# A mixture-of-experts layer: the last expert's rows added from on-chip memory instead of through device memory

### What does this kernel compute?

```
idx = top 2 experts of each token (within its best group)
gate = w_sel / sum(w_sel)                        # two weights per token
h = silu(xblk @ w_gate[e]) * (xblk @ w_up[e])    # expert e, its block of tokens
yb = h @ w_down[e]
y = zeros.at[token].add(yb * gate)               # every token: two rows, weighted and added
out = layer_norm(ALPHA * x1 + y)
```

### Which lines change?

- The last expert's rows don't go to `y_rows` any more. They stay on chip as two float32r tiles, already weighted: `last_y[0]` (ACT) and `last_y[1]` (DVE, the rest). A matrix of zeros and ones, `at_token`, says which slot belongs to which token. In combine PE adds, for every tile and half, two float32r products of `at_token` with `last_y`.
- `y_rows` must hold zeros where the last expert's rows would be. POOL sets a tile to zero at the stage's start and scatters it once, after `gather(4)` and `scatter(0)`.
- The weight of each slot of the last expert is fetched: POOL stores the gates to a new array `share_d` (two DMAs of 1024 separate numbers), waits for them, and gathers `share` (one number a slot). This stands on POOL between `scatter(27)` and `scatter(28)`, behind a wait for the gates.
- For that, DVE makes the gates earlier, in four parts, each put between `low_w(e+1, ., 0)` and `times_up(e)` of experts 27 to 30. The chain `over` (now eight instructions) moves from the stage's end to between `body(30)` and `times_up(31)`.
- The rows of tiles 0 and 1 are loaded by SP at the end of the experts' stage, into places of weights no longer needed; combine loads the other six tiles.
- Combine: four accumulator tiles instead of two, `scale` moved ahead of the former tile's `norm`, the root's table loaded by an extra small root ahead of the first `diag`, first and last tile joined in halves, the last result written and stored in halves, no unneeded products in combine (three in the overflow stage's empty branch instead).

The diff, cut:

```diff
+def load_rows(eng, k, t, landed):
+    for n, y in enumerate(rows_of(k, t)):
+        eng.dma_start(y, k.y_rows[n * T + t * P:n * T + (t + 1) * P, :]).then_inc(landed, 16)
...
# experts, sync
+                for b in range(2):
+                    sp.wait_ge(y_out[b], ROWS_OUT[b])
+                sp.wait_ge(rows_cleared, 16)
+                sp.wait_ge(used[1], E + 1)
+                for t in range(ROWS_AHEAD):
+                    load_rows(sp, k, t, k.y_in[t])
...
# experts, gpsimd
                 pool.sem_inc(y_free, 2)
+                nc.gpsimd.memset(nought, 0.0).then_inc(cleared, 1)
+                nc.gpsimd.memset(share[:, :], 0.0).then_inc(cleared, 1)
                 for e in range(2, E):
                     pool.wait_ge(x_turned, e + 1)
                     gather(pool, k, e, e % 2)
                     if e >= 4:
                         scatter(e - 4)
-                for e in range(E - 4, E):
+                    if e == 4:
+                        pool.wait_ge(cleared, 2)
+                        pool.indirect_dma_start(k.y_rows, bass.IndirectOffsetOnAxis(ap=k.slot_row[:, E - 1:E], axis=0), nought, None,
+                                                bounds_check=2 * T - 1, oob_is_err=False).then_inc(rows_cleared, 16)
+                pool.wait_ge(shared, 2)
+                for n in range(2):
+                    pool.dma_start(k.share_d[n * T:(n + 1) * T].rearrange("(t p) a -> p (t a)", p=P), k.gates[:, :, n],
+                                   allow_slow_non_contiguous=True).then_inc(share_out, 16)
+                pool.wait_ge(share_out, 32)
+                pool.indirect_dma_start(share[:, :], None, k.share_d, bass.IndirectOffsetOnAxis(ap=k.slot_row[:, E - 1:E], axis=0),
+                                        bounds_check=2 * T - 1, oob_is_err=False).then_inc(share_in, 16)
+                for e in range(E - 4, E - 1):
                     scatter(e)
+                for b in range(2):
+                    pool.wait_ge(y_out[b], ROWS_OUT[b])
...
# experts, scalar
-                act.wait_ge(last_done, 2)
-                act.wait_ge(y_free, E)
-                nc.scalar.copy(y[1][:, HALF:D], ps_u[:, :]).then_inc(last_kept, 1)
+                act.wait_ge(share_in, 16)
+                for half, ps in enumerate((ps_g, ps_u)):
+                    act.wait_ge(last_done, half + 1)
+                    nc.scalar.activation(k.last_y[0][:, half * HALF:(half + 1) * HALF], ps[:, :], ACT.Copy, scale=share[:, :]
+                                         ).then_inc(last_high, 1)
...
# experts, vector
+                pairs(dve, body, 0, E // 2 - 3, 1)
+                body(E - 5, 1, True, lambda: pick(0))
+                body(E - 4, 0, True, lambda: pick(1))
+                body(E - 3, 1, True, add_choices)
+                body(E - 2, 0, False, divide)
                 over = Chain(dve, over_last)
...
+                over(nc.vector.tensor_copy(kept_token[:, :], k.slot_token[:, E - 1:E]))
+                over(nc.vector.tensor_tensor_scan(iota[:, :], mat(k, "ones"), mat(k, "ones"), -1.0, ALU.mult, ALU.add))
+                over(nc.vector.tensor_tensor(from_tile[:, :], kept_token[:, :].to_broadcast([P, NT]), mat(k, "slot0", NT), ALU.subtract))
+                times_up(E - 1)
+                low_w(E, 1, LAST_DOWN)
...
+                nc.vector.tensor_tensor(k.at_token[:, :].rearrange("p (t a) -> p t a", a=P), iota[:, :].unsqueeze(1).to_broadcast(
+                    [P, NT, P]), from_tile[:, :].unsqueeze(2).to_broadcast([P, NT, P]), ALU.is_equal).then_inc(listed, 1)
+                dve.wait_ge(share_in, 16)
+                for half, ps in enumerate((ps_g, ps_u)):
...
+                    nc.vector.scalar_tensor_tensor(k.last_y[1][:, at], ps[:, :], share[:, :], k.last_y[0][:, at], ALU.mult, ALU.subtract
+                                                   ).then_inc(last_kept, 1)
...
# combine, tensor
-                for n in range(IDLE_PRODUCTS):
-                    nc.tensor.matmul(ps[1][:, 1, :], k.high[n % 3][:, 0:P], k.high[n % 3][:, 0:HALF], start=True, stop=True)
...
+                        for n, y in enumerate(rows_of(k, t)):
+                            nc.tensor.matmul(out, diag[t % 2][n][:, :], y[:, ends[half]], start=(n == 0), stop=False)
+                        for n in range(2):
+                            m = nc.tensor.matmul(out, at_token[:, t, :], k.last_y[n][:, ends[half]], start=False, stop=(n == 1))
+                        m.then_inc((half_weighted, weighted)[half], 1)
...
# combine, scalar
                 act.wait_ge(eps_set, 1)
-                for b in range(2):
-                    act.wait_ge(k.y_out[b], 8 * E)
+                nc.scalar.activation(warm[:, :], eps[:, :], ACT.Sqrt).then_inc(table_in, 1)
...
# combine, vector
+                join_halves(0, 0)
+                scale(0)
+                for t in range(1, LAST):
+                    join(t)
+                    scale(t)
+                    norm(t - 1)
+                join_halves(LAST, 1)
+                scale(LAST)
+                norm(LAST - 1)
```

More of the change, by code:

```diff
@@ L3353, in experts @@
     with Space(nc, "ex") as s:
-        high, low = k.high, [s.sb(f"low{n}", [P, KD * DE], F32R) for n in range(3)]
+        high, low = k.high, k.low
         xb = k.xb
@@ L3652, in _, with body @@
                 low_h(0)
-                def body(e, b, more=True):
+                def body(e, b, more=True, between=lambda: None):
                     low_w(e + 1, 1 - b, 0)
+                    between()
                     times_up(e)
@@ L3735, in blocks @@
                         pass
+                behind()
             with eng.Else():
-                pass
+                instead()
         with s.block() as block:
@@ L3800, in list_over, with idle @@
                     pe.wait_ge(over_listed, 2)
-                blocks(pe, body, list_over)
+                def idle():
+                    for n in range(IDLE_AHEAD):
+                        mm(ps_y[:, n % 2, :], k.high[0][:, 0:P], k.high[0][:, 0:HALF], start=True, stop=True)
+                blocks(pe, body, list_over, instead=idle)
             @block.scalar
@@ L3876, in _ @@
                 blocks(dve, body, list_over)
+TILES_AHEAD = 4
 def combine(nc, k):
@@ L4120, in trunk, with part_sb, part_again @@
             k.landed.append(landing.enter_context(nc.sbuf_tensor("landed2", [P, KD * DE], F32)))
-            k.high = [landing.enter_context(nc.sbuf_tensor(f"high{n}", [P, KD * DE], F32R)) for n in range(3)]
+            part_at = {}
+            def part_sb(name):
+                part_at[name] = nc.sbuf_base
+                return landing.enter_context(nc.sbuf_tensor(name, [P, KD * DE], F32R))
+            def part_again(name, over):
+                return nc.alloc_sbuf_tensor_at(name, [P, KD * DE], F32, offset=part_at[over])
+            k.high, k.low = ([part_sb(f"{name}{n}") for n in range(3)] for name in ("high", "low"))
+            k.rows_kept = [[part_again(f"rows{n}{half}", f"{name}{half + 1}") for half in range(2)]
+                           for n, name in enumerate(("high", "low"))]
+            k.w_over = [part_again(f"w_over{n}", name) for n, name in enumerate(("high0", "low0", "low1"))]
+            k.last_y = [landing.enter_context(nc.sbuf_tensor(f"last_y{n}", [P, D], F32R)) for n in range(2)]
+            k.at_token = landing.enter_context(nc.sbuf_tensor("at_token", [P, D], F32R))
+            k.y_in = [landing.enter_context(nc.semaphore(f"y_in{t}")) for t in range(NT)]
             k.y_out = [landing.enter_context(nc.semaphore(f"y_out{b}")) for b in range(2)]
```

185 lines of the change are left out of this document (99 added, 86 removed).

### What did one profiled run look like?

One profiled execution on the slowest core, in us unless ns is written; L12 is line 12 of the kernel. 1 busy time (PEld: TensorE's weight loads), 2 busy tenths in 40 slices (PEclk: granted clock), 3 DMA queues, 4 the chain that ended last, 5 costly groups with the idle time before them and its releaser, 6 DMA issues. The chain is left out here.

```text
span 2137.0 us, 36542 instructions
## 1 busy us (share of the span) xinstructions
PE 2057.9 (96%) x14735; PEld 1672.3 (78%) x14736; DVE 1269.5 (59%) x1293; ACT 925.3 (43%) x1070; POOL 514.0 (24%) x371
## 2 busy tenths in 40 slices
PE   8998899999999999999999999999899999999996
PEld 6777777766787887888887788788788888888882
DVE  4767422224411565346568814356888888888885
ACT  4672122233101454022245512002677777777763
POOL 4232311112250101333423332201222222222100
PEclk9999999999999999999999999999899999999998
DMA  4445534424430543321133432241799999999986
GB/s 152 136 125 192 181 106 132 124 86 163 166 138 24 141 113 119 137 79 50 47 121 119 137 130 79 85 165 59 282 404 388 387 388 386 384 381 383 386 331 241
DMA packets 138137, 408.48 MB, mean 191 GB/s; under 512 B 38736, under 2 KB 60112, under 8 KB 112800
## 3 DMA queue, kind: packets, MB, share of 16 engines
q1 hardware_dynamic: 123104, 367.40, 48.9%
q10 hardware_dynamic: 5552, 22.02, 2.7%
q0 software_dynamic: 9360, 17.32, 2.1%
HBM read 353.53 MB, written 69.93 MB: 198 GB/s over the span
## 5 line engine op out<-in xcount | busy, mean ns | idle before, releaser
L3625 DVE TENSOR_TENSOR ex_sb_low<-landed,high 128x2048 fp32r<-128x2048 f32 x192 | 431.2, 2288 | 61.3 <-ACT high L3552 57.8
L3552 ACT CAST high<-landed 128x2048 fp32r<-128x2048 f32 x186 | 346.0, 1910 | 38.3 <-PE ex_ps_u L169 37.5
L3426 POOL DMA_INDIRECT y_rows<-ex_sb_y,slot_row x32 | 32.2, 1005 | 438.4 <-ACT ex_sb_y L3567 434.1
L167 PE MATMUL ex_ps_g<-high,ex_sb_xt 128*128 128x512 f32 x260 | 104.1, 400 | 0.0
L167 PE MATMUL ex_ps_u<-high,ex_sb_xt 128*128 128x512 f32 x260 | 101.5, 390 | 0.5 <-DVE ex_sb_low L3625 0.5
L169 PE MATMUL ex_ps_g<-high,ex_sb_xt 128*128 128x512 f32 x260 | 101.7, 391 | 0.0
L168 PE MATMUL ex_ps_g<-ex_sb_low,ex_sb_xt 128*128 128x512 f32 x260 | 101.6, 391 | 0.0
L169 PE MATMUL ex_ps_u<-high,ex_sb_xt 128*128 128x512 f32 x260 | 101.3, 390 | 0.0
L168 PE MATMUL ex_ps_u<-ex_sb_low,ex_sb_xt 128*128 128x512 f32 x260 | 101.3, 389 | 0.0
L169 PE MATMUL ex_ps_y<-high,ex_sb_ht 128*128 128x512 f32 x248 | 96.8, 390 | 0.0
L167 PE MATMUL ex_ps_y<-high,ex_sb_ht 128*128 128x512 f32 x248 | 96.7, 390 | 0.0
(11 more groups left out here) (709 smaller groups left out, 5564.1 us busy)
## 6 DMA issues: line engine op xcount, KB each, us to landing
landed<-exp_up SPq DMA_DIRECT2D x64, 1024.0 KB, 8.0
landed<-exp_gate SPq DMA_DIRECT2D x64, 1024.0 KB, 7.5
landed<-exp_down SPq DMA_DIRECT2D x62, 1024.0 KB, 8.3
chunk_ch<-slab SPq DMA_DIRECT2D x4, 2048.0 KB, 7.5
merged_d<-room SPq DMA_DIRECT2D x16, 512.0 KB, 2.9
landed<-ssm_c SPq DMA_DIRECT2D x16, 512.0 KB, 4.7
cb_sb_y<-y_rows SPq DMA_DIRECT2D x16, 512.0 KB, 9.5
si_sb_w<-w_tiles SPq DMA_DIRECT2D x14, 512.0 KB, 3.6
```

Source lines behind the costliest of these rows:

```text
L167: nc.tensor.matmul(out, lhs[0], rhs[0], start=start, stop=False)
L3426: pool.indirect_dma_start(k.y_rows, bass.IndirectOffsetOnAxis(ap=k.slot_row[:, e:e + 1], axis=0), y[e % 2][:, :], None, bounds_check=2 * T ...
L3552: nc.scalar.copy(part_half(high[part], h), part_half(k.landed[part], h)).then_inc(high_ready[part], 1)
L3625: nc.vector.tensor_tensor(part_half(low[part], half), part_half(k.landed[part], half), part_half(high[part], half), ALU.subtract).then_inc ...
```

### How long did it take before?

| | us |
|---|---|
| median of 3 runs | 2140.88 (2140.18 to 2141.78) |
| profiled execution, its own time | 2138.76 |
| profiled execution, span | 2137.0 |
| experts' stage, about | 1508 to 2085 |
| combine, first unneeded product to the end of the span | 2088.16 to 2137.0 |

### What did the forecast say?

PE was taken as the bound, busy for 96% of the span. A loss of 6.5 us from POOL's wait less a gain of 2.0 made 4.5 on the 2140.88 median: 2145.4 us, 8 in 10 from 2139.5 to 2153.

### Faster or slower?

About level: a run takes 0.42% more time than it did.

| | before | after |
|---|---|---|
| median of 6 runs, us | 2140.53 (2137.41 to 2142.35) | 2148.07 (2146.80 to 2152.04) |
| profiled execution, its own time | 2138.76 | 2150.22 |
| its span | 2137.0 | 2148.4 |

The ratio is 1.0042, with a 95% interval of 1.0031 to 1.0053: slower by some 9 us (7.5 by these medians), where 4.5 was predicted and the range went to 12.

What follows compares the result with a forecast made beforehand.

Steps and rivals of the forecast that it cites:

- P + 10.8: End of experts' stage: `times_up(31)` can start 10.8 us after POOL comes to scatter 28 (7.95 plus 2.9 for `over`).
- P: Time POOL comes to scatter 28: put at 2067.6; above 2061.1 the relay moves one for one, a loss of 6.5 us.
- The landing: Share stores on POOL's queue: 2.2 us from issue to landing taken, upper end 7.3.
- the issue: Share stores on POOL: 2.9 us taken for each issue, bounds 0.72 and 5.8, with 0.3 between.
- the gather's 1.8: POOL after the stores' landing: 1.8 us, from 0.77 to start and 1.0 to issue the share gather, counted in P.
- The third rival: Share stores wait behind x1's loads: P 2075 to 2078.5, a loss of 14 to 17 us, 2153 to 2156; chance 0.13.
- PE idle ahead of `down(30)` is harmless: During POOL's hold PE keeps enough slack: `down(30)` is ready 3 us before DVE's last part.
- The tail: From PE's last product through combine: a gain of 2.0 us, ends a gain of 3.2 and a loss of 1.0.
- the combine's start: After the experts' stage ends at 2084.8, PE's first combine product at 2089.85 instead of 2093.84: 4.0 us early.
- The meetings: Between experts' stage and combine: 2.3 us as before plus 0.3 for the semaphore, combine starting at 2087.4.
- the half clock: Combine's tile 0 may run at half clock without the unneeded products: between 0 and 2.0 us, 1.0 taken.
- The pace: In combine, PE becomes the bound at 4.39 us a tile, above DVE's 4.14.

Runs made afterwards that it cites:

- e1_order: On the changed kernel: POOL issues scatter 28 ahead of the share stores and scatter 29 before waiting for them; 2143.11 us, ratio 1.0023.
- e2_one_store: On the changed kernel: the two share stores become one 8 KB store, 64 bytes in a row per partition, POOL's order kept; 2142.35 us, ratio 1.0015.
- e5_order_one: On the changed kernel: the edits of e1_order and e2_one_store together, plus seven DVE operations for each slot's place; 2139.88 us, ratio 1.0009.
- e4: On the changed kernel: combine leaves out the last expert's four products per tile and their part of the output; 2146.08 us, ratio 1.0048.
- e9: On e5_order_one: the warm square root moved behind the first four diagonals, rows still loaded ahead; 2137.48 us, ratio 0.9992.
- e12: On e11: 6 instead of 12 idle products behind the last expert's, 2 instead of 3 at combine's head; 2135.81 us, ratio 0.9987.
- e3: On the changed kernel: 16 idle PE products behind the last expert's products and 8 ahead of combine's first; 2147.77 us, ratio 1.0040.
- e10: On e5_order_one: 12 idle products behind the last expert's, 4 instead of 3 in the empty branch, 3 at combine's head; 2140.39 us, ratio 1.0004.
- e11: On e5_order_one: the edits of e9 and e10 together; 2137.69 us, ratio 0.9996.
- e6: On e5_order_one: no rows loaded ahead, waits for the last scatters moved from the experts' stage to combine's head; 2141.43 us, ratio 1.0015.
- e7: On e6: 12 idle PE products added at combine's head; 2140.34 us, ratio 1.0011.
- e8: On e7: the warm square root moved behind the first four diagonals; 2139.82 us, ratio 1.0007.

### Why the prediction came out as it did

**The direction and the mechanism were right.** POOL's wait ahead of scatter 28 holds `keep_y(29)`, and the relay behind it moves one for one: the copy began at 2071.75 and `times_up(31)` at 2082.52, 10.8 later, as the step "P + 10.8" has it, with the chain `over` at 2.9 us (2079.61 to 2082.5). e1_order, with P back, gives the whole of it back.

**The landing was mis-sized, and the issue too, the other way.** P was put at 2067.6, or 2068.25 with the 0.65 us by which this execution was late; it came at 2071.75. The two issues cost 1.91 us with the gap instead of 2.9 + 0.3 + 2.9, and the gather's 1.8 were not on the path to ACT at all; but the landing took 12.2 us behind the second issue, not 2.2, and more than the upper end of 7.3. The net error is 3.5 us: a loss of 10.1 instead of 6.5. That it is so small is luck: the landing alone missed by 10 us, and the issues and the gather, put 6 us too high, hid most of that. The step that failed is the one that chose 2.2 because "the weights' last load is over by then". It was not: in the kernel before this load landed at some 2064.6 (x1 was asked for on its landing), 7 us after the first store's issue as the prediction had it. The stores went in beside it, and both were slow. The packets read from the earlier trace rows did not come either: the view from 2055 to 2072 has 64 packets on POOL's queue for both stores, not 2048.

The rule of the Trainium skill ("DMA: Bandwidth & Descriptors", Rules for kernel authors) that spoke against the strided last dimension agrees with e2_one_store, in which one store of 64-byte pieces takes 5.8 us instead of 10.7 to 12.4. The fixed cost of some 2.0 us in the Trainium skill ("DMA: Bandwidth & Descriptors", Anatomy of one DMA) is too little for every share store here: the measured 5.2 to 12.4 us decide. The Trainium skill ("DMA: Bandwidth & Descriptors", Rules for kernel authors) advises to issue a DMA early and to wait for it late, and that is what e1_order does, for 4 to 5 us.

**The third rival was the wrong way round.** It had the stores wait behind x1; in fact x1 waited behind the stores. The prediction left x1's loads where they were and gave their start no cost: the first starts when the last half of the weights has landed, and that came 5.8 us late (43.5 us after the mark in after and in e1_order, 37.8 before). In after this is covered by POOL's hold; e1_order, without the hold, lays it bare, and e5_order_one shows its price, 4.3 us.

**PE idle ahead of `down(30)` is harmless**: nearly. After 7.26 us of idleness PE runs 12 products at the lower clock, 0.43 us apart instead of 0.23, and starts the last 24 products at 2088.55, 0.34 us after DVE's last low part (2088.21) instead of 0.14 before. These 0.2 us are in the 10.1.

**The tail: a gain of 2.0 was foreseen, 0.65 was lost**, from two terms. First, the combine's start: the stage's end to PE's first product was put at 5.05 us (2084.8 to 2089.85; the terms named for it add up to 4.8) and took 6.6 (2095.67 to 2102.30). The meetings, put at 2.6 with the semaphore, took 4.5 to ACT's table load; the table, the root and two matrices took 2.1. Two things that the prediction put at nothing make the difference. One is the three idle products that the change puts into the empty branch: in the kernel before nothing stood there, and here they took 1.1 us. The other is SP. The rows of two tiles, said to be "there by then", were there when PE came to them, but they were only asked for at 2095.04, and the four issues went on until 2096.79, 1.1 us after DVE's end. In after, e1, e2 and e4, where SP's issues end last, the branch's products begin 1.9 to 2.0 us after them; in e5 to e9 and e12, where DVE ends last, 1.8 to 1.9 us after DVE. (These 1.9 and the 0.45 behind the products make the 2.3 of the kernel before.) So SP held the meeting in after; that is read from these profiles, and no run moves SP's issues alone. Second, the half clock: put at 1.0 between 0 and 2.0, it cost 2.0 (4.17 us for the first half of tile 0, against 2.2). The pace was right: PE is the bound with 4.365 us a tile (4.39 foreseen), and e4_no_last shows DVE free at 4.04.

**The start and the gates' parts: nothing.** The 0.65 us at 2052 lie within the bound of 0.7, and within the us by which executions differ; no run took these parts away by themselves, so this stays open.

### What carries over to other kernels?

A wait on a queue costs what stands behind it, so a store and the gather that reads it are issued apart, with the queue's other work between them; and the form of a tiny store is no detail, since it can hold up the megabytes loaded beside it (1 MB in 13.7 us instead of 8.0). Follow a delayed transfer to the next one that waits for its buffer: here the price of the single numbers was hidden under POOL's hold and would have shown as soon as the hold was mended. When a stage's unneeded products are taken out, look at what PE does between the last needed product and the next: a few products in the gaps were worth some 1 to 2 us (e12 against e9), but too many of them held the engines' meeting, and those in the empty branch stood in it each time.

### What was not expected of the hardware?

- Two stores of 1024 single float32 numbers, 4 KB each: issued in 0.98 us each or less, landed after 9.3 to 12.4 us in the four profiles that have them, in after with the DMA engines recorded as all but idle for 6.5 of these (2064.5 to 2071). A 1 MB load of weights in flight beside them landed after 13.7 us instead of 8.0, also in e1_order (12.2 and 12.6 in e3 and e4); with the one store the longest was 8.9. What the engines do in these 6.5 us the trace doesn't show.
- One store of 8 KB in 64-byte pieces still took 5.2 to 5.8 us, and the gather of 128 numbers behind it 6.1 to 8.1.
- With idle products in between, the granted clock fell to 1.2 GHz behind gaps of 1.78, 0.42 and 1.18 us in e10, and stayed at 2.4 GHz through gaps of 1.99 and 0.42 us in e12. The gaps alone don't settle it: behind 1.78 and 0.42 us it fell in e3 and held in e11, and behind 3.36 to 3.38 us it was full in e5, e6 and e7 and half in e8 and e9. These are single profiles, so it isn't shown how often the clock holds in e12.
